# Retention of a head in four chunks of 128 tokens with carried states, and the head's steps in another order

### Which function is being tuned?

```
def step(s, blk):
    qc, kc, vc = blk
    att = jnp.einsum('bhtd,bhsd->bhts', qc, kc) * dmat
    o = (jnp.einsum('bhts,bhse->bhte', att, vc)
         + jnp.einsum('bhtd,bhde->bhte', qc * q_decay, s))
    s = s_decay * s + jnp.einsum('bhsd,bhse->bhde', kc * k_decay, vc)
    return s, o
```

### What does the change do?

The retention is computed as the reference writes it, in four chunks of 128 tokens. `att` is now one step of four products of 128x128 within the chunks, and the decay table is 128 wide. `rkTl` transposes the four key chunks; ACT scales them by their decays on the way out of PSUM. `KVl0` to `KVl2` each multiply one chunk of keys by its values in both directions (two products of 256 columns), and DVE carries the state on by one chunk in each direction. `ro` makes the output, per half and chunk three products of 128 columns: values by `att`, and the states of both directions by the decayed queries. The decay of a whole chunk is computed once, in the prologue. `att0` to `att3`, `av0` to `av3` and `rstate` are gone.

The second part is the list `STEPS` in a new order. Among others: `b.e`, `lns'` and `gates` come behind `q.a`; `mod0` comes ahead of `prep1` and `mul0`; `prep2`, `job1` and `KVc` come between the products of `pa`; `rv0.b` comes ahead of `job2`; `strip` comes behind `pb1.0'` and ahead of `rv0.e`; `Trv0` comes behind `job5`; `rg1.d` comes behind `job9`; `job10`, `KVf` and `KVb` come to the end, and `ro` ahead of `hgo`.

```diff
 STEPS = [
-    "f.a", "hstat'", "rmean'", "f.b", "rcent'", "f.d", "f.c", "f.e", "rvar'",
-    "b.a", "b.b", "b.d", "b.c", "b.e", "hgn'", "hp", "lns'", "gates", "norms'",
-    "q.a", "q.b", "q.d", "v.a", "v.b", "v.d", "v.c", "v.e", "prep0",
-    "rk.a", "Tv", "prep1", "mul0", "rk.b", "mod0", "rk.d", "rk.c", "rk.e", "job0", "mul1", "pa.0'", "pa.1'", "pa.2'", "pa.3'", "prep2",
-    "job1", "KVc", "pb0.0'", "mul2", "pb0.1'", "prep3", "post1", "rv0.a", "job2", "prep4", "mul3", "post2", "strip",
-    "rv0.b", "rv0.d", "rv0.c", "rv0.e",
-    "job3", "pb1.0'", "prep5", "mul4", "pb1.1'", "post3", "Trv0", "rg0.a", "job4", "prep6", "mul5", "post4", "rg0.b", "rg0.d", "mod1",
-    "job5", "prep7", "mul6", "post5", "rv1.a", "rv1.b", "rv1.d", "rv1.c", "rv1.e", "job6", "mul7",
-    "rq.a", "job7", "mul8", "post6", "prep9", "post7", "rq.b", "rq.d", "Trv1", "rg1.a", "job8", "mod2", "prep10", "mul9", "post8",
-    "rg1.b", "rg1.d", "job9", "prep11", "rkT", "mul10", "mul11", "g.a", "job10", "g.b", "KVf", "rKV", "g.d",
-    "att0", "KVb", "att1", "av0", "att2", "av1", "att3", "av2", "hgo", "av3", "mod3", "rstate",
+    "f.a", "hstat'", "rmean'", "f.b", "rcent'", "f.d", "f.c", "f.e", "rvar'", "b.a", "b.b", "b.d", "b.c", "hgn'", "hp", "q.a",
+    "b.e", "lns'", "gates", "q.b", "v.a", "v.b", "norms'", "v.c", "q.d", "v.d", "prep0", "rk.a", "v.e", "Tv", "rk.b", "mod0",
+    "prep1", "mul0", "rk.c", "rk.d", "rk.e", "job0", "mul1", "pa.0'", "pa.1'", "prep2", "pa.2'", "job1", "KVc", "pa.3'",
+    "pb0.0'", "mul2", "pb0.1'", "prep3", "post1", "rv0.a", "rv0.b", "job2", "prep4", "mul3", "rv0.d", "post2", "rv0.c", "pb1.0'",
+    "strip", "rv0.e", "rkTl", "job3", "prep5", "mul4", "pb1.1'", "rg0.a", "post3", "job4", "mod1", "prep6", "mul5", "rg0.b",
+    "post4", "rg0.d", "job5", "prep7", "Trv0", "rv1.a", "mul6", "rv1.b", "post5", "rv1.c", "job6", "rq.a", "mul7", "job7",
+    "rv1.d", "mul8", "post6", "rv1.e", "prep9", "rq.b", "post7", "rq.d", "Trv1", "rg1.a", "mod2", "job8", "prep10", "rg1.b",
+    "mul9", "post8", "job9", "prep11", "mul10", "rkT", "g.a", "mul11", "rKV", "KVl0", "KVl1", "KVl2", "att", "rg1.d", "mod3",
+    "g.b", "job10", "KVf", "KVb", "g.d", "ro", "hgo",
 ]
...
+                        act.activation(heads[:, :, GCF], heads[:, :, LGF], ACT.Exp, scale=float(P))
+                        act.activation(heads[:, :, GCB], heads[:, :, LGB], ACT.Exp, scale=float(P))
...
+                                elif name == "rkTl":
+                                    pe.wait_ge(rk_ready, of(h, 1, 1))
+                                    transposes(h, name, lambda t: rk[:, t * P:(t + 1) * P], NT)
                                 elif name == "rKV":
                                     wait_free(pe, name, h, "rkT", "Trv1", "Trv1c")
                                     for d in range(2):
@@ -690,28 +699,34 @@
                                             m = pe.matmul(at(name)[:, d * 256:(d + 1) * 256], kw[:, NC * d + c, :], rv[:, NT + c, :],
                                                           start=(c == 0), stop=(c == NC - 1))
                                     m.then_inc(full[bank_of[name]], 1)
-                                elif name.startswith("att"):
+                                elif name.startswith("KVl"):
+
                                     i = int(name[3:])
-                                    if i == 0:
-                                        pe.wait_ge(rk_ready, of(h, 1, 1))
-                                        pe.wait_ge(rq_ready, of(h, 1, 1))
+                                    wait_free(pe, name, h, "rkTl", "Trv0", "Trv0c", "Trv1", "Trv1c")
+                                    for d, c in ((0, i), (1, NT - 1 - i)):
+                                        m = pe.matmul(at(name)[:, d * 256:(d + 1) * 256], kwl[d][:, i, :], rv[:, c, :], start=True, stop=True)
+                                    m.then_inc(full[bank_of[name]], 1)
+                                elif name == "att":
+                                    pe.wait_ge(rk_ready, of(h, 1, 1))
+                                    pe.wait_ge(rq_ready, of(h, 1, 1))
                                     wait_free(pe, name, h)
-                                    pe.matmul(at(name), rk[:, i * P:(i + 1) * P], rq[:, :], start=True, stop=True).then_inc(full[bank_of[name]], 1)
-                                elif name.startswith("av"):
-                                    i = int(name[2:])
-                                    if i == 0:
-                                        wait_free(pe, "ro0", h)
-                                        wait_free(pe, "ro1", h)
-                                    wait_emptied(pe, f"att{i}", h)
-                                    for e in range(2):
-                                        m = pe.matmul(at(f"ro{e}"), rv[:, i, e * P:(e + 1) * P], ratt[i % 2][:, :], start=(i == 0), stop=False)
-                                    m.then_inc(rav_done, 1)
-                                elif name == "rstate":
-                                    wait_emptied(pe, "rKV", h)
+                                    for c in range(NT):
+                                        cs = slice(c * P, (c + 1) * P)
+                                        m = pe.matmul(at(name)[:, cs], rk[:, cs], rq[:, cs], start=True, stop=True)
+                                    m.then_inc(full[bank_of[name]], 1)
+                                elif name == "ro":
+                                    wait_free(pe, "ro0", h)
+                                    wait_free(pe, "ro1", h)
+                                    wait_emptied(pe, ("att", "rKV", "KVl0", "KVl1", "KVl2"), h)
                                     pe.wait_ge(mul_done, of(h, NJ, 12))
                                     for e in range(2):
-                                        for d in range(2):
-                                            m = pe.matmul(at(f"ro{e}"), rS[:, 2 * d + e, :], E[1][:, d * L:(d + 1) * L], start=False, stop=(d == 1))
+                                        es = slice(e * P, (e + 1) * P)
+                                        for c in range(NT):
+                                            cs = slice(c * P, (c + 1) * P)
+                                            pe.matmul(at(f"ro{e}")[:, cs], rv[:, c, es], ratt[0][:, cs], start=True, stop=False)
+                                            for d in range(2):
+                                                m = pe.matmul(at(f"ro{e}")[:, cs], rS[:, d, c, es], E[1][:, d * L + c * P:d * L + (c + 1) * P],
+                                                              start=False, stop=(d == 1))
                                         m.then_inc(full[6 + e], 1)
...
-                                        act.activation(e[:, 0:L], tpos[:, :], ACT.Exp, scale=hp[:, LGF:LGF + 1])
-                                        act.activation(e[:, L:2 * L], tpos[:, ::-1], ACT.Exp, scale=hp[:, LGB:LGB + 1]).then_inc(exp_done, 1)
+                                        act.activation(dec[:, 0, :], tpos[:, :], ACT.Exp, scale=hp[:, LGF:LGF + 1])
+                                        act.activation(dec[:, 1, :], tpos[:, ::-1], ACT.Exp, scale=hp[:, LGB:LGB + 1]).then_inc(exp_done, 1)
...
-                                    act.activation(rS[:, :, :], chunks(at(step)), ACT.Copy).then_inc(free[bank_of[step]], 1)
+                                    act.activation(rS[:, 0, 0, :], at(step)[:, 0:256], ACT.Copy)
+                                    act.activation(rS[:, 1, NT - 1, :], at(step)[:, 256:512], ACT.Copy).then_inc(free[bank_of[step]], 1)
+                                elif step == "rkTl":
+                                    wait_full(act, step, h)
+                                    act.activation(kwl[0][:, :, :], chunks(at(step)[:, 0:(NT - 1) * P]), ACT.Copy, scale=hp[:, WC + 1:WC + 2])
+                                    act.activation(kwl[1][:, ::-1, :], chunks(at(step)[:, P:NT * P]), ACT.Copy,
+                                                   scale=hp[:, WC + NC:WC + NC + 1]).then_inc(free[bank_of[step]], 1)
...
-                                        dve.tensor_tensor(e[:, 0:L], e[:, 0:L], rq[:, :], ALU.mult)
-                                        dve.tensor_tensor(e[:, L:2 * L], e[:, L:2 * L], rq[:, :], ALU.mult).then_inc(mul_done, 1)
+                                        for d in range(2):
+                                            m = dve.tensor_tensor(chunks(e[:, d * L:(d + 1) * L]), chunks(rq[:, :]),
+                                                                  dec[:, d, :].unsqueeze(1).to_broadcast([P, NT, P]), ALU.mult)
+                                        m.then_inc(mul_done, 1)
                                 elif name.startswith("post"):
                                     j = int(name[4:])
 
@@ -993,18 +1016,24 @@
                                         m = dve.scalar_tensor_tensor(out=S[:, n, :], in0=S[:, c, :], scalar=cdec[:, d, c:c + 1],
```

(26 more changed lines are left out.)

32 lines of the change are left out of this document (19 added, 13 removed).

### What does the profiler show before the change?

One profiled execution on the slowest core, in us unless ns is written; L12 is line 12 of the kernel. 1 busy time (PEld: TensorE's weight loads), 2 busy tenths in 40 slices (PEclk: granted clock), 3 DMA queues, 4 the chain that ended last, 5 costly groups with the idle time before them and its releaser, 6 DMA issues. The chain is left out here.

```text
span 1855.5 us, 22101 instructions
## 1 busy us (share of the span) xinstructions
PE 1671.6 (90%) x7747; PEld 1314.7 (71%) x7747; DVE 895.9 (48%) x1333; ACT 662.5 (36%) x913; POOL 663.6 (36%) x345
## 2 busy tenths in 40 slices
PE   6689989988988998898998899897999799999997
PEld 1577767677676776776767777674787588888885
DVE  1476287277357537618735754764345533333002
ACT  4435423343342442433334334242233422322113
POOL 1434225224233432522423343340344244444441
PEclk9899989999999998999999999998999899999999
DMA  8122122122211212212121222120332233333221
GB/s 312 50 57 80 46 69 71 54 63 62 68 45 57 79 57 62 74 45 71 54 68 56 67 58 68 57 79 23 113 101 80 68 91 91 101 91 99 94 90 68
DMA packets 212667, 140.82 MB, mean 76 GB/s; under 512 B 4641, under 2 KB 197793, under 8 KB 212641
## 3 DMA queue, kind: packets, MB, share of 16 engines
q1 hardware_dynamic: 212640, 140.47, 25.3%
HBM read 138.36 MB, written 2.10 MB: 76 GB/s over the span
## 5 line engine op out<-in xcount | busy, mean ns | idle before, releaser
L251 POOL TENSOR_TENSOR wlo<-raw,whi 128x1024 fp32r<-128x1024 f32 x202 | 502.8, 2489 | 1100.9 <-ACT whi L247 1100.9
L257 PE MATMUL bank<-hx_hi,whi 128*128 128x512 f32 x1184 | 496.9, 420 | 50.2 <-DVE acc_b L885 29.6
L258 PE MATMUL bank<-hx_lo,whi 128*128 128x512 f32 x1184 | 475.4, 402 | 0.0
L259 PE MATMUL bank<-hx_hi,wlo 128*128 128x512 f32 x1184 | 474.5, 401 | 0.0
L247 ACT ACTIVATE whi<-raw 128x1024 fp32r<-128x1024 f32 x202 | 213.3, 1056 | 308.1 <-PE bank L259 287.1
L257 PEld LDWEIGHTS bank<-hx_hi,whi 128*128 128x128 f32 x1184 | 230.7, 195 | 113.0 <-issue 58.6
L259 PEld LDWEIGHTS bank<-hx_hi,wlo 128*128 128x128 f32 x1184 | 230.6, 195 | 51.3
L258 PEld LDWEIGHTS bank<-hx_lo,whi 128*128 128x128 f32 x1184 | 231.6, 196 | 49.4 <-issue 5.0
L257 PE MATMUL bank<-hc_hi,whi 128*128 128x256 f32 x384 | 116.5, 303 | 30.0 <-DVE modt L896 30.0
L810 ACT ACTIVATE E<-E 128x1024 f32<-128x1024 f32 x56 | 59.3, 1059 | 218.0 <-DVE E L932 217.9
L258 PE MATMUL bank<-hc_lo,whi 128*128 128x256 f32 x384 | 115.4, 300 | 0.0
(11 more groups left out here) (266 smaller groups left out, 2589.8 us busy)
## 6 DMA issues: line engine op xcount, KB each, us to landing
raw<-in_w_in_dram SPq DMA_DIRECT2D x104, 512.0 KB, 3.9
mraw<-in_w_mod_dram SPq DMA_DIRECT2D x32, 512.0 KB, 4.0
raw<-in_w_ffn_gate_dram SPq DMA_DIRECT2D x22, 512.0 KB, 3.8
raw<-in_w_ffn_up_dram SPq DMA_DIRECT2D x22, 512.0 KB, 3.8
raw<-in_w_ffn_down_dram SPq DMA_DIRECT2D x22, 512.0 KB, 3.3
wm<-in_w_mod_dram SPq DMA_DIRECT2D x4, 2048.0 KB, 8.5
raw<-in_w_proj_ret_dram SPq DMA_DIRECT2D x16, 512.0 KB, 3.7
xt<-in_x_dram SPq DMA_DIRECT2D x2, 2048.0 KB, 12.9
```

The lines of the kernel that those rows point to most:

```text
L251: pool.tensor_tensor(wlo[slot][:, :], raw[slot][:, :], whi[slot][:, :].bitcast(F32), ALU.subtract).then_inc(lo_done, 1)
L257: pe.matmul(dst, whi[slot][:, cols], pick(pair[0]), start=start, stop=False)
L258: pe.matmul(dst, whi[slot][:, cols], pick(pair[1]), start=False, stop=False)
L259: return pe.matmul(dst, wlo[slot][:, cols], pick(pair[0]), start=False, stop=stop)
```

### How fast was the old version?

| | us |
|---|---|
| median of 3 runs | 1856.88 |
| lowest and highest run | 1856.56, 1857.29 |
| span of the profiled execution | 1855.5 |
| PE busy | 1671.6 (90%) |
| DVE busy | 895.9 (48%) |
| ACT busy | 662.5 (36%) |
| POOL busy | 663.6 (36%) |
| TensorE clock granted, mean | 0.953 |

### What happened to the run time?

Run time went down by 4.5%.

The changed kernel takes 1773.2 us (median of 4 runs, 1769.5 to 1774.1), the kernel before 1857.1 in the same measurement (1856.6 to 1859.1): a ratio of 0.9545, 95% interval 0.9530 to 0.9559. That is 84 us faster. The forecast was 1743; the time lies in its range of 1693 to 1785, and 1 us from the 1772 of the first rival. That it comes so near is in part luck: the rival has the hold in every head of the loop and a first head 9 us shorter, and the runs show the hold in five of seven and a first head 4.3 us shorter.

The account below looks back on a forecast made before the run. PE bounds the kernel: 126.4 us of products plus stops and slow clock make 137.0, with 1.5 added 138.5 a head against 153.1. Seven gains of 14.6 and 11 in the first head give 1743 us, range 1693 to 1785.

Parts of the forecast that it names:

- rival 1: Between `mod0` and `pa`: POOL's `wlo` of pb0 holds `mul1`, PE stops 3.6 us, head 142.3, total 1772; chance 0.14.
- Products, 0.223 for 128 columns, 4.5 us a head: Retention on PE: narrow products cost 0.223 us each, 9.2 us a head instead of 13.8, gaining 4.5 a head.
- The rival that narrow products do not shrink: Retention on PE: 128-column products cost 0.43 us, so PE loses 1.2 a head; total 1789, chance 0.04.
- `mod0`, a stop of 2.3 us: Ahead of `rk.c`: DVE's copy comes earlier, PE's stop shrinks from 4.2 to 2.3 us, slow clock remains.
- `post1`, `job10`: Ahead of `job2` and at `job10`: PE's waits for `post1` (2.7 us) and kTf (1.9 us) a head go.
- The stop ahead of rg0, 4.5 us with two held instructions of `mul4`: Between `pb1` and rg0: POOL's `wlo` and `mraw` hold two multiplications; PE stops 4.5 us, nothing won.
- Slow clock, 1.7 us a stop: Behind a PE stop: some 3.4 us at half clock, costing 1.7 us of work.
- A head of 138.5 us: Steady loop head: 137.0 us of products, stops and slow clock plus 1.5, against 153.1 before.
- for part of the risk behind `mod0`, I add 1.5: Sum of a loop head: 1.5 us added for small waits and part of the risk behind `mod0`.
- if `rk.c` is slow, the margin holds: Between `mod0` and `pa`: with slow `rk.c`, the 0.2 us margin keeps POOL's `wlo` from holding `mul1`.
- The first head, 11 us: First head: no late steps; gains 4.5 from products, 1.9 + 1.7 at `job10`, 2.8 at `job2`: 11 us.
- The sum: Whole span: 1855.5 less 7 x 14.6 for loop heads and 11 for the first gives 1742; median 1743.

Follow-up runs that it names:

- e2: The old retention (one 512x512 attention in four blocks) in the changed kernel's new order of steps: 1790.0 us, ratio 0.9665 to the kernel before.
- e3: The changed kernel, with POOL's `wlo` of pb0 (in the first head, of rg0) waiting until DVE is through with `mul1`: 1750.3 us, ratio 0.9449.
- e1: The new retention in the old order of steps, with `rkTl` behind `post3`: 1838.4 us, ratio 0.9914 to the kernel before.
- e4: The changed kernel with `mod0` back behind `prep1` and `mul0`, all else as changed: 1756.2 us, ratio 0.9479.
- e6: e3 with `strip` moved behind `pb1.1'` and POOL's modulation sum of rg0 waiting for `mul4`: 1721.4 us, ratio 0.9295.
- e7: e3 with eight thrown-away products of 256 columns on PE in the stop ahead of `rg0.a`, heads after the first only: 1737.0 us, ratio 0.9383.

### Why was the prediction right or wrong?

- **Products, 0.223 for 128 columns, 4.5 us a head:** right. `ro` takes 5.36 us for 24, the four transposes of `rkTl` take 0.43 (407.94 to 408.37) where the sum had an unsourced 0.4, and e2 against e3 is some 4.5 us a head. The rival that narrow products do not shrink is out. What e1 adds, and the prediction did not say: in the old order, with `rkTl` where I put it, less than half of the 36 us came (14 to 16).
- **`mod0`, a stop of 2.3 us:** right in size (2.26). Wrong in worth: the prediction said that DVE's chain behind it "is not earlier than before, which matters below", and then let it stand at 0.2 us of margin. e4 shows what the earlier `mod0` does: it lets POOL in earlier in the loop and makes `mul1` late in the first head, and costs 17 us of the run.
- **`post1`, `job10`:** right. Neither wait is in the list.
- **The stop ahead of rg0, 4.5 us with two held instructions of `mul4`:** right, 4.57 with 2.60 and 2.11. It was said to be no gain, and e6 shows that the stop need not be there: the order of `strip` and one wait of POOL's are worth 29 us against e3.
- **Slow clock, 1.7 us a stop:** right in kind (e7), too small ahead of rg0. In the kernel before, the 7 us behind that stop run at 0.76 in six of the loop's seven heads, 1.7 us lost. In the changed kernel they run at 0.80, 0.64, 0.57, 0.77, 0.64, 0.56 and 0.76, which is 1.4 to 3.1 us lost, 2.3 in the mean, behind a stop of 4.6 us each time. The held heads differ with it: the clock there is 0.80 and 0.77 in those of 141.2 and 141.5 us, 0.57 and 0.56 in those of 142.8.
- **A head of 138.5 us:** right for the two heads in which `mul1` is free (138.9, 138.8) and for every head of e3 (138.7), wrong for the other five. The step that failed is the choice between the forecast and rival 1, at "for part of the risk behind `mod0`, I add 1.5" and "if `rk.c` is slow, the margin holds". I took it that the stop of 2.3 us brings the clock down in each head, as a longer one did before. It does so in two of seven (0.65, 0.66) and not in the other five (1.00), and where it doesn't, the hold is there as rival 1 has it: PE's stop is 3.97 us (3.6 foretold), a head 141.3 to 142.8 (142.3). The likelier case had 0.55, and rival 1 its 0.14: a margin of 0.2 us in a walk made with durations of 0.2 us and more was no ground for four to one.
- **The first head, 11 us:** wrong, 4.3 from first product to first product. "Has no late steps" was the step that failed: the change makes one. DVE and PE of the changed kernel there:

```profile
113.14 2.83 DVE L972 TENSOR_TENSOR E<-E,q 128x512 f32<-128x512 f32 x1
...
117.93 1.48 DVE L974 TENSOR_TENSOR E<-E,kb 128x256 f32<-128x256 f32 x1
119.46 1.86 PE L682 MATMUL bank<-E 128*128 128x128 f32 x7 [7.59 <-DVE E L974]
```

  All three of its instructions are held, and PE stops for 7.59 us. With POOL waiting (e3) the first head is 6.0 us shorter; with `mod0` back at its place (e4) it is 7.7 shorter. The prediction had walked the order of the loop. In the first head DVE has no `norms'` and is idle for 7.7 us ahead of the copy of `mod0`; by the old list it does `prep1` and `mul0` in that time, by the new one it waits with them, and `mul1` comes late enough to meet POOL.
- **The sum:** the forecast gain of the span was 113.2 us, and 83.6 came: 29.6 are missing. Six distances of heads miss 17.3: 12.7 are the four held heads among them, against 138.9, and the rest 0.4 a head above 138.5 and 0.4 a head that the heads of before are shorter than the 153.1 of the sum. The first head misses 6.4 (by the copies), the stretch from the eighth head's copy to the end 7.6; the prologue gives 1.7 back. For the 7.6 I have no full account: the eighth head's `mul1` is held too (at 1086), and from this head's copy to DVE's last emptying of `pb1` it is 174.0 us here and 170.8 in e3, so the hold is some 3.2. The tail is the same in both kernels (551.3 and 551.1 us). What the other 4.4 are was not taken apart.

### What carries over to other kernels?

An instruction of DVE with two SBUF operands that starts while a long one of POOL runs was held to its end here (0.69 us became 2.84), so the order to check is not only who waits for whom but who starts just before whom; if PE waits behind the held one, let POOL wait for it, or make POOL's work early by freeing what triggers it. A step that is made earlier on the engine that bounds the kernel makes its releases earlier too: follow each release to what it starts. When a stop is filled or removed, count the slow clock behind it; where a stop can't be removed, products whose result is thrown away can keep the clock up, if they end before the stop does (e7).

### What did the runs show of the hardware?

- The hold does not depend on the size of the held instruction. In the prologue of the kernel before, one of 16 columns is held for 2.35 us beside POOL; in the changed kernel the same one takes 0.35. POOL makes two `wlo` in a row there, 4.65 us together, from 47.55 before and from 47.25 after, so the second begins near 49.88 and 49.58. Before, the small instruction starts just behind that point and is held to the end of the second; after, it starts 0.3 us ahead of it and is held to the end of the first only. This 2.0 us is the likely source of the first head's earlier start. It is not tied to the change: in e1, whose prologue is the changed kernel's, the same instruction is held for 2.14 us again, and the first head's copy comes at 69.56 (before 70.23, changed 68.45). It was not tried by itself. First before, then after:

```profile
49.89 2.35 DVE L473 SCALAR_TENSOR_TENSOR sc<-modt,chan 128x16 f32<-128x16 f32 x1
```

```profile
49.28 0.35 DVE L473 SCALAR_TENSOR_TENSOR sc<-modt,chan 128x16 f32<-128x16 f32 x1
```

- What is held is more than `mul` and its like. In the changed kernel a scaling of `kf` by a column of `hp` (TENSOR_SCALAR, 128x512), begun 0.12 us behind a `wlo`, takes 2.62 us, and the one of `kb` right behind it 0.47. Eight casts of 128x512 in the tail (L1293) take 2.36 to 2.39 us beside a `wlo`, where one of this size takes 0.42 elsewhere (L1068). These read one tensor, out of SBUF, the first of them a column of scalars besides. Instructions that read a PSUM bank were not held beside it: `acc_b` stays at 0.69, the merge by masks (L999) at 0.73 to 0.76.
- A slower clock of PE made a head 2.4 to 4.0 us shorter (138.9 against 141.3 and 142.8), since it put POOL behind `mul1`. A stop of the same 2.3 us brought the clock down in two of seven heads of the changed kernel, in three of e3's, in all of e2's and in none of e7's; what decides that was not settled.
- Eight thrown-away products of 256 columns in a stop of 4.6 us kept the granted clock at 1.00 where it was 0.50 behind the stop.
